# Sixteen of the 32 output-projection units are placed between the attention items of a one-layer decoder block

## The chip, the cores and the metric

The kernel runs on all 8 cores of one Trainium2 chip. The metric is the device time of the slowest core in microseconds (us). There are four tiles of 128 query rows; two cores share a tile, and each of the two computes all of its attention and its own half of the 2048 columns of the last matrix product. The cores don't exchange data.

## The reference

```python
mod = silu(c) @ w_ada + b_ada
shift1, scale1, gate1, shift2, scale2, gate2 = split(mod, 6)
h = rms_norm(x, norm1_g) * (1 + scale1) + shift1
fq, fk, fv, fz, nq, kc, vc, ksl, vsl, kw, vw, gz = split(h @ w_in)
# 8 heads with a forget gate, causal:
p = softmax(fq @ fk.T * 128**-0.5 + (c_i - c_j));  o_fox = p @ fv
# 8 heads with three branches: compressed, selected, window:
o_nsa = g0 * o_cmp + g1 * o_slc + g2 * o_win
x = x + gate1 * (concat(o_fox, o_nsa) @ w_out)
h = rms_norm(x, norm2_g) * (1 + scale2) + shift2
x = x + gate2 * (relu(h @ w_up) ** 2 @ w_down)
```

SEQ is 512, D is 2048, the heads are 128 wide, the hidden width of the MLP is 8192, everything is float32.

## The kernel before

**Pieces.** All weights arrive as pieces of 128 x 1024 float32 (0.52 MB), in one fixed stream of 505 pieces that SyncE (SP) issues in order. A piece of a product's weights is a *unit*. ScalarE copies it, rounded, into `w_hi` (`split_hi`, L340), VectorE writes the rest into `w_lo` (`split_lo`, L346), and TensorE multiplies three times per half, hi\*hi, lo\*hi and hi\*lo (L450 to L452): six 512-column matmuls per unit. `w_hi` and `w_lo` have three buffers (`HL`), so the split of unit n waits until unit n-3 is done. A piece of `w_ada` (an *ada* piece) is instead multiplied by one column of silu(c) and accumulated; sixteen make a *section* of the modulation vector, which 8 one-column matmuls then sum over partitions (`section_sums`, L438). The pieces land in a ring of 6 slots (`w_raw`), and from the first unit of the output projection on in 13 more, in key and value memory that attention has finished with (`keys_values`); SP waits for a slot's last user before it issues the next load into it, and a list of guards frees each of the 13.

**Phases.** Each phase is a block; all engines meet between blocks. The front phase projects keys, values and queries. `phase_attention` runs 24 *items*: item 0 to 7 are the heads of the first group, item 8 to 23 are head (i-8)//2 with branch (i-8)%2. Every engine runs a loop over i = 0 ... 26 written out by hand, in which an item is spread over three turns:

- TensorE in turn i: `scores(i)` (mask matmul L1172, scores L1183, into product bank i % 2), the extra transposes and small products of `TASKS` that `AT` puts there, `turn(i-2)` (four transposes of the probabilities, L1190), `values(i-3)` (L1206), and in turn 20 and 22 the compressed branch (L1214). Turns 1 to 6 also hold the 16 units of the compression network.
- VectorE: `maximum(i)` (L1407), then `normalise(i-1)`: clamp (L1412), reciprocal (L1414) and a 128x512 multiply by 1/sum, for items 8 to 23 by the branch's gate too (L1419, L1422). In turns 12, 14 and 15 it also makes the compressed branch's softmax (L1431 to L1461).
- ScalarE: `exp(i)` (L1302), `copy(i-2)` of the transposed probabilities (L1309), and reads of the tasks' banks.
- The output comes out in four groups of four heads (`OUT_AT` = turns 6, 10, 20, 26), split into `o_hi` and `o_lo`.

The last ada section (16 pieces) is done there as well: ScalarE multiplies one piece per turn by its column (`scale_late`, L383; 14 of them in turns 10 to 23), GpSimd (POOL) adds them up (`accumulate_late`, L393 and L396); the last two fall in the next phase.

`phase_out` then does the output projection: 4 blocks of 512 columns (product bank 0 to 3) times 8 units, in the order block by block. Between them gate1 is spread over the partitions (diagonal matrices on VectorE L1662, product with ones L1571, read L1607), and after each block VectorE multiplies by the gate (L1672), POOL adds x (L1738), ScalarE squares and sums (L1603). After the 32nd unit come the last section's sums, the second norm, the transposes and the first 8 units of the up product; `phase_mlp` does the other 120 up units and 64 down units.

Of the kernel before, what the change touches and what calls it, by code (L numbers as in the profile page):

```python
# [22 lines left out]
P = 128  # L23
# [72 lines left out]
UNIT_END = UNIT_DOWN + FT  # L96

# [25 lines left out]
def weight_stream():  # L123
# [9 lines left out]
    left = [("ada", a) for a in range(PER * ADA1, POOL_FIRST)]  # L133
# [18 lines left out]
def sums_before():  # L152
# [3 lines left out]
    for q in range(HALF_SECTIONS, POOL_ADA):  # L156
# [58 lines left out]
ATTENTION_LIMIT = load_limit(PLACE["ada", POOL_EARLY - 1] + 1)  # L215
# [47 lines left out]
def lay_out(inputs):  # L263
# [16 lines left out]
    for e in range(2):  # L280
        out = own_first(w["w_out"][0], e, 1).reshape(KT // 2, 2, P, 4, 512).transpose(3, 0, 2, 1, 4).reshape(32, P, PIECE)
        up = own_first(w["w_up"][0], e, 0).reshape(KT // 2, 2, P, 16, 512).transpose(3, 0, 2, 1, 4).reshape(128, P, PIECE)
# [31 lines left out]
def load_pieces(sp, A, s, first, last, guards=()):  # L314


    for i in range(first, last):
        kind, x = STREAM[i]
        if BEFORE[i] is not None:
            before, y = STREAM[BEFORE[i]]  # L320
            if before == "ada" and y >= POOL_FIRST:
                sp.wait_ge(s.pool_used, y - POOL_FIRST + 1)
# [55 lines left out]
def scale_late(nc, act, s, first, last):  # L378

    for a in range(first, last):  # L380
        i, k = PLACE["ada", a], a % PER
        landed(act, s, i)
        nc.scalar.activation(s.slots[SLOT[i]], s.slots[SLOT[i]], ACT.Copy, scale=s.c_col[:, 3, k:k + 1]).then_inc(s.late_scaled, 1)  # L383


def accumulate_late(nc, pool, s, first, last):

    for a in range(first, last):
        j, k = divmod(a - POOL_FIRST, PER)
        piece, acc = s.slots[SLOT[PLACE["ada", a]]], s.acc_late[:, j]  # L390
        pool.wait_ge(s.late_scaled, a - POOL_FIRST + 1)
        if k == 0:
            nc.gpsimd.tensor_copy(acc, piece).then_inc(s.pool_used, 1)  # L393
        else:
            pool.wait_ge(s.pool_used, a - POOL_FIRST)
            nc.gpsimd.tensor_tensor(acc, acc, piece, ALU.add).then_inc(s.pool_used, 1)  # L396


def late_section(nc, dve, s, j):
# [4 lines left out]
    nc.vector.tensor_tensor(s.late[:, q, 8 * half:8 * half + 8], s.mb[2][:, 8 * j:8 * j + 8], s.cols[:, 0, b:b + 8],  # L404
# [3 lines left out]
def vector_stream(nc, dve, s, first, last):  # L408

    for i in range(first, last):  # L410
# [3 lines left out]
        elif x < POOL_FIRST:  # L414
# [4 lines left out]

def section_sums(nc, pe, s, q):  # L420

    j = q - 1
    if j < POOL_ADA:
        pe.wait_ge(s.ada_used, last_of(q) + 1)
    else:
        pe.wait_ge(s.pool_used, PER * (j - POOL_ADA + 1))
# [8 lines left out]
    else:  # L435
        acc = s.acc[:, q % 2] if j < POOL_ADA else s.acc_late[:, j - POOL_ADA]
        for t in range(8):
            mm = nc.tensor.matmul(s.mb[2][:, 8 * j + t:8 * j + t + 1], acc[:, t * P:(t + 1) * P], s.ones[:, 0:1],  # L438
# [104 lines left out]
def phase_front(nc, A, s, sb):  # L543
    with ExitStack() as ctx:
# [207 lines left out]
        def _(pe):  # L752
# [67 lines left out]
            section_sums(nc, pe, s, POOL_ADA)  # L820
# [3 lines left out]
        def _(dve):  # L824
# [177 lines left out]
            late_section(nc, dve, s, POOL_ADA - 1)  # L1002
# [5 lines left out]
def phase_attention(nc, A, s):  # L1008


    with ExitStack() as ctx:
# [13 lines left out]
        kn, kst = sb("cmp_keys", [64, 2, HD]), sb("cmp_stats", [64, 4])  # L1025
# [15 lines left out]
        aux_ready, turned, turned_read, cs_read = sem("fox_aux_ready"), sem("turned"), sem("turned_read"), sem("cmp_scores_read")  # L1041
        c_v, c_e, c_pad = sem("cmp_vector"), sem("cmp_exp"), sem("cmp_pad")
# [12 lines left out]
        SCALE_AT = range(10, 10 + POOL_EARLY - POOL_FIRST)  # L1055
        CMP_AT = {20: 0, 22: 1}
        OUT_AT = {6: 0, 10: 1, 20: 2, 26: 3}

        def await_task(eng, t):
# [874 lines left out]
```

## Time and profile before

| | |
|---|---|
| three timed runs | 988.4, 994.3, 1008.5 us, median 994.3 us |
| profiled execution | 988.3 us |
| its span on the slowest core (core 2) | 986.5 us |
| outside the span | 1.8 us |
| spans of the eight cores | 973.4 to 986.5 us |
| busy: TensorE, VectorE, ScalarE, POOL | 896.1, 766.6, 528.5, 118.9 us |
| moved from memory | 272.98 MB, mean 277 GB/s |

The busy time of an engine is a sum over phases with different limits. All times of the trace are counted from the start of the core's span, so that the phases can be found by them: attention runs from about 484 to 617 us, the output projection from 618 to 674 us, then follow norm and transposes, and the up and down products from 681 us to the end.

### The profile page before, as it was taken

What the parts mean: (1) busy time and instruction counts of PE and PEld (TensorE: products, weight loads), DVE (VectorE), ACT (ScalarE), POOL (GpSimd) and SP (SyncE); (2) the same over time, 40 slices, a digit from 0 to 9 for tenths busy, and PEclk for the clock granted to TensorE, in tenths of its full rate; (3) what the DMA queues carried; (4) which work ended last, traced back from release to release, by engine and by line L of the source; (5) the groups of instructions that cost most, each with busy time, mean ns of one, the idle gap of its engine ahead of it and who ended that gap; (6) DMA issues with size and microseconds to landing.
All of it is one profiled execution on the core that took longest, in us unless ns stands there. A gap on an engine that the chain in (4) does not pass through costs nothing. (4 is left out here: it accounts for less than half of the span.)

```text
span 986.5 us, 11190 instructions; the slowest of 8 cores (973.4 to 986.5 us)
## 1 busy us (share of the span) xinstructions
PE 896.1 (91%) x4023; PEld 722.3 (73%) x4032; DVE 766.6 (78%) x858; ACT 528.5 (54%) x768; POOL 118.9 (12%) x78
## 2 busy tenths in 40 slices
PE   0789999999998999998867679898999999999997
PEld 0778888888887878786656567566788888777776
DVE  1668666778869788888688686788788788888887
ACT  4333324331434343343555666667677777777775
POOL 0000000000000000000197056210101111110000
PEclk9998787779999999999988899999888888999999
DMA  8879895989977999998744594797899999999992
GB/s 275 296 234 317 289 292 163 326 252 335 320 254 225 323 322 332 312 325 279 248 142 154 163 299 160 251 321 253 261 322 320 321 316 322 325 333 337 330 338 83
DMA packets 75175, 272.98 MB, mean 277 GB/s; under 512 B 8390, under 2 KB 9033, under 8 KB 74608
## 3 DMA queue, kind: packets, MB, share of 16 engines
q1 hardware_dynamic: 75024, 272.15, 85.6%
q8 instruction: 32, 0.52, 0.2%
q14 instruction: 23, 0.19, 0.1%
q0 software_dynamic: 96, 0.12, 0.0%
HBM read 271.59 MB, written 0.52 MB: 276 GB/s over the span
## 5 line engine op out<-in xcount | busy, mean ns | idle before, releaser
L340 ACT ACTIVATE w_hi<-w_raw 128x1024 fp32r<-128x1024 f32 x177 | 185.9, 1059 | 217.3 <-DMA w_raw<-in_weights 124.5
L346 DVE TENSOR_TENSOR w_lo<-w_raw,w_hi 128x1024 fp32r<-128x1024 f32 x177 | 227.4, 1295 | 90.0 <-ACT w_hi L340 88.1
L346 DVE TENSOR_TENSOR w_lo<-keys_values,w_hi 128x1024 fp32r<-128x1024 f32 x150 | 190.8, 1282 | 36.2 <-ACT w_hi L340 33.8
L340 ACT ACTIVATE w_hi<-keys_values 128x1024 fp32r<-128x1024 f32 x150 | 158.7, 1060 | 55.3 <-PE product_bank L452 55.1
L450 PE MATMUL product_bank<-w_hi,act_hi 128*128 128x512 f32 x384 | 161.3, 420 | 12.3 <-DVE w_lo L346 7.1
L374 DVE SCALAR_TENSOR_TENSOR ada_acc<-w_raw,c_col,ada_acc 128x1024 f32<-128x1024 f32 x125 | 160.1, 1281 | 8.5 <-DMA w_raw<-in_ada 2.8
L452 PE MATMUL product_bank<-w_hi,act_lo 128*128 128x512 f32 x384 | 159.1, 414 | 0.0
L451 PE MATMUL product_bank<-w_lo,act_hi 128*128 128x512 f32 x384 | 158.8, 413 | 0.0
L450 PE MATMUL product_bank<-w_hi,o_hi 128*128 128x512 f32 x320 | 139.2, 435 | 10.2 <-DVE w_lo L346 5.1
L452 PE MATMUL product_bank<-w_hi,o_lo 128*128 128x512 f32 x320 | 133.2, 416 | 0.0
L451 PE MATMUL product_bank<-w_lo,o_hi 128*128 128x512 f32 x320 | 133.1, 416 | 0.0
L450 PEld LDWEIGHTS product_bank<-w_hi,act_hi 128*128 128x128 f32 x384 | 78.4, 204 | 32.5 <-DVE w_lo L346 10.9
L450 PEld LDWEIGHTS product_bank<-w_hi,o_hi 128*128 128x128 f32 x320 | 65.8, 206 | 36.9 <-DVE w_lo L346 19.7
L452 PEld LDWEIGHTS product_bank<-w_hi,act_lo 128*128 128x128 f32 x384 | 78.2, 204 | 16.8
L451 PEld LDWEIGHTS product_bank<-w_lo,act_hi 128*128 128x128 f32 x384 | 78.5, 204 | 15.8
L452 PEld LDWEIGHTS product_bank<-w_hi,o_lo 128*128 128x128 f32 x320 | 65.9, 206 | 14.0
L451 PEld LDWEIGHTS product_bank<-w_lo,o_hi 128*128 128x128 f32 x320 | 66.0, 206 | 12.0 <-issue 1.0
L450 PE MATMUL product_bank<-w_hi,u_hi 128*128 128x512 f32 x128 | 51.2, 400 | 0.1
L452 PE MATMUL product_bank<-w_hi,u_lo 128*128 128x512 f32 x128 | 50.2, 393 | 0.0
L451 PE MATMUL product_bank<-w_lo,u_hi 128*128 128x512 f32 x128 | 50.2, 392 | 0.0
L1858 POOL TENSOR_TENSOR relu<-relu 128x512 f32<-128x512 f32 x16 | 26.0, 1626 | 197.6 <-ACT relu L1802 197.6
L656 ACT ACTIVATE keys_values<-product_bank 128x512 f32<-128x512 f32 (+1 forms) x36 | 17.2, 501 | 48.9 <-PE product_bank L452 48.8
(252 smaller groups left out, 1203.0 us busy)
## 6 DMA issues: line engine op xcount, KB each, us to landing
w_raw<-in_weights SPq DMA_DIRECT2D x177, 512.0 KB, 6.6
keys_values<-in_weights SPq DMA_DIRECT2D x150, 512.0 KB, 6.4
w_raw<-in_ada SPq DMA_DIRECT2D x145, 512.0 KB, 7.1
front_work<-in_ada SPq DMA_DIRECT2D x12, 512.0 KB, 8.3
keys_values<-in_ada SPq DMA_DIRECT2D x12, 512.0 KB, 8.2
keys_values<-in_x SPq DMA_DIRECT2D x4, 1024.0 KB, 11.6
act_slots<-in_ada SPq DMA_DIRECT2D x7, 512.0 KB, 19.0
tabs<-in_tabs SPq DMA_DIRECT2D x1, 640.0 KB, 7.4
```

Of the source, the lines that this page charges most:

```text
L340: nc.scalar.activation(s.w_hi[:, n % HL], s.slots[SLOT[i]], ACT.Copy).then_inc(s.w_hi_ready, 1)
L346: nc.vector.tensor_tensor(s.w_lo[:, n % HL], s.slots[SLOT[i]], s.w_hi[:, n % HL].bitcast(F32), ALU.subtract).then_inc(s.w_lo_ready, 1)
L374: nc.vector.scalar_tensor_tensor(out=s.acc[:, q % 2], in0=s.slots[SLOT[i]], scalar=c, in1=s.acc[:, q % 2], op0=ALU.mult, op1=ALU.add).then ...
L450: nc.tensor.matmul(out, a_hi, b_hi, start=start, stop=False)
L451: nc.tensor.matmul(out, a_hi, b_lo, start=False, stop=False)
L452: return nc.tensor.matmul(out, a_lo, b_hi, start=False, stop=stop)
L656: copy = nc.scalar.activation(out, s.gb[m][:, c], ACT.Copy)
L1858: nc.gpsimd.tensor_tensor(v, v, v, ALU.mult).then_inc(sq_done, 1)
```

## The change

- The 32 units of the output projection have a new order (`OUT_ORDER`): first units 0 to 3 of all four column blocks (they need heads 0 to 7 only), then units 4 to 7 of all four.
- The first 16 are done inside the attention loop, one at the end of each of TensorE's turns 11 to 26. Their results stand in misc banks 0, 3, 2, 1. Bank 0 is needed again for the last group of heads, so ScalarE copies that partial result to SBUF in turn 15 (`out_kept_half`), and VectorE adds it back in `phase_out`. `phase_out` does the other 16.
- The last ada section goes to VectorE, one multiply-accumulate per piece (L392 of the new kernel) in turns 10 to 25; ScalarE's and POOL's part in it is gone. Its pieces alternate with the units in the stream.
- VectorE keeps clamp and reciprocal, and for items 8 to 23 multiplies the 128x1 column by the gate; the 128x512 multiply is ScalarE's (`normalise`, L1333 of the new kernel), between `copy(i-2)` and what else the turn holds.
- Gate and transposes in `phase_out` use other banks. SP may issue 17 more pieces before the end of attention (`ATTENTION_LIMIT` 318 instead of 301).

```diff
+OUT_ORDER = [(nb, u) for half in range(2) for nb in range(4) for u in range(4 * half, 4 * half + 4)]
+OUT_EARLY = 16
...
         if n == UNIT_OUT + AHEAD:
-            out += [("ada", a) for a in range(POOL_FIRST, PER * ADA)]
+            out += [("ada", a) for a in range(LATE_FIRST, LATE_FIRST + 2)]
+        elif UNIT_OUT + AHEAD < n <= UNIT_OUT + AHEAD + LATE_END - LATE_FIRST - 2:
+            out.append(("ada", LATE_FIRST + 2 + n - UNIT_OUT - AHEAD - 1))
...
+def accumulate_late(nc, dve, s, a):
...
+        nc.vector.scalar_tensor_tensor(out=acc, in0=piece, scalar=c, in1=acc, op0=ALU.mult, op1=ALU.add).then_inc(s.late_used, 1)
...
-        SCALE_AT = range(10, 10 + POOL_EARLY - POOL_FIRST)
+        LATE_AT = range(10, 10 + LATE_END - LATE_FIRST)
+        W_OUT_AT = {11 + k: k for k in range(OUT_EARLY)}
+        KEEP_AT = 15
...
-            accumulate_late(nc, pool, s, POOL_FIRST, POOL_EARLY)
...
+            def out_unit(k):
+
+                nb, u = OUT_ORDER[k]
+                if u == 0:
+                    pe.wait_ge(o_lo, 2 if nb < 3 else 3)
+                    if nb == 1:
+                        await_task(pe, TASK["keys", 3])
+                    if nb == 2:
+                        await_task(pe, TASK["cmp_probs", 1])
+                row_unit(nc, pe, s, UNIT_OUT + k, [s.mb[0] if nb == 0 else out_own_bank(s, nb)], s.o_hi, s.o_lo, 2 * u,
+                         u == 0, u == 3 and nb == 0)
...
+                if i in W_OUT_AT:
+                    out_unit(W_OUT_AT[i])
...
+            def normalise(i):
+                act.wait_ge(*((r_ready, 2 * i + 2) if i < FOX else (r_gated, i - FOX + 1)))
+                nc.scalar.activation(p[:, i % 3, :], p[:, i % 3, :], ACT.Copy, scale=rinv[:, 1, i % 2:i % 2 + 1]).then_inc(pn_ready, 1)
...
+                if i == KEEP_AT:
+                    act.wait_ge(s.unit_used, UNIT_OUT + 4)
+                    nc.scalar.activation(s.out_kept_half[:, :], s.mb[0][:, :], ACT.Copy).then_inc(s.out_kept, 1)
...
-            for nb in range(NB):
-                for u in range(8):
-                    row_unit(nc, pe, s, UNIT_OUT + 8 * nb + u, [s.gb[nb]], s.o_hi, s.o_lo, 2 * u, u == 0, u == 7)
+            for i in range(OUT_EARLY):
+                nb, u = OUT_ORDER[OUT_EARLY + i]
+                row_unit(nc, pe, s, UNIT_OUT + OUT_EARLY + i, [out_own_bank(s, nb)], s.o_hi, s.o_lo, 2 * u,
+                         nb == 0 and u == 4, u == 7)
```

On TensorE, turn 23, the last one with scores, and turn 24, before the change (product bank 1 takes the scores, misc bank 0 the values):

```order
L1172 MATMUL product_bank1<-mask_bf,ident_bf 128x512
L1183 MATMUL product_bank1<-kT,nqrT 128x512
L1190 MATMUL product_bank3<-base_consts,probs 128x128 x4
L1206 MATMUL misc_bank0<-probsT,keys_values 128x128 x4
L1190 MATMUL product_bank2<-base_consts,probs 128x128 x4
L1206 MATMUL misc_bank0<-probsT,keys_values 128x128 x4
```

The same turns after it:

```order
L1182 MATMUL product_bank1<-mask_bf,ident_bf 128x512
L1193 MATMUL product_bank1<-kT,nqrT 128x512
L1200 MATMUL product_bank3<-base_consts,probs 128x128 x4
L1218 MATMUL misc_bank0<-probsT,keys_values 128x128 x4
L452 MATMUL misc_bank1<-w_hi,o_hi 128x512
L453 MATMUL misc_bank1<-w_lo,o_hi 128x512
L454 MATMUL misc_bank1<-w_hi,o_lo 128x512
L452 MATMUL misc_bank1<-w_hi,o_hi 128x512
L453 MATMUL misc_bank1<-w_lo,o_hi 128x512
L454 MATMUL misc_bank1<-w_hi,o_lo 128x512
L1200 MATMUL product_bank2<-base_consts,probs 128x128 x4
L1218 MATMUL misc_bank0<-probsT,keys_values 128x128 x4
```

A unit of six matmuls now stands at the end of the turn, ahead of the next turn's work.

On VectorE, turn 14 before the change (the last two rows belong to the compressed softmax):

```order
L1407 TENSOR_REDUCE neg_max<-product_bank0 128x1
L1412 TENSOR_SCALAR row_inv<-row_sum 128x1
L1414 RECIPROCAL row_inv<-row_inv 128x1
L1422 TENSOR_SCALAR probs<-probs,row_inv,gates 128x512
L1446 TENSOR_TENSOR cmp_probs<-cmp_probs,tabs 128x256 x2
L1448 TENSOR_REDUCE cmp_soft<-cmp_probs 128x8
```

The same turn after it:

```order
L1440 TENSOR_REDUCE neg_max<-product_bank0 128x1
L1447 TENSOR_SCALAR row_inv<-row_sum 128x1
L1449 RECIPROCAL row_inv<-row_inv 128x1
L1454 TENSOR_TENSOR row_inv<-row_inv,gates 128x1
L1479 TENSOR_TENSOR cmp_probs<-cmp_probs,tabs 128x256 x2
L1481 TENSOR_REDUCE cmp_soft<-cmp_probs 128x8
L351 TENSOR_TENSOR w_lo<-keys_values,w_hi 128x1024
L392 SCALAR_TENSOR_TENSOR keys_values<-keys_values,c_col 128x1024
```

The 128x512 multiply is a 128x1 multiply now, and two operations on 128x1024 stand at the end.

## Rows read from the trace of the kernel before

**Rows 1.** Stretches: us; busy (count) of PE, PEld, DVE, ACT, POOL; clock; DMA share, GB/s

```profile
563.60:617.00 53.40, 45.32 (x274) 34.80 (x277) 39.48 (x70) 36.13 (x65) 31.63 (x14) 0.94 0.66 217
618.00:673.70 55.70, 50.64 (x200) 36.41 (x201) 46.24 (x38) 39.35 (x45) 12.09 (x5) 1.00 0.92 299
697.70:844.00 146.30, 146.20 (x578) 120.78 (x579) 117.14 (x100) 105.29 (x112) 17.53 (x11) 0.81 0.97 312
844.00:986.50 142.50, 136.85 (x591) 105.34 (x590) 122.40 (x103) 103.02 (x103) 8.48 (x5) 0.99 0.87 290
```

**Rows 2.** TensorE in order of time, turn 17: start, duration, line, output<-inputs

```profile
581.18 0.38 PE L1172 MATMUL product_bank<-mask_bf,ident_bf 128*128 128x512 bf16 x1
581.39 1.02 PE L1183 MATMUL product_bank<-kT,nqrT 128*128 128x512 f32 x2
582.25 0.60 PE L1190 MATMUL product_bank<-base_consts,probs 128*128 128x128 f32 x4
582.69 1.06 PE L1206 MATMUL misc_bank<-probsT,keys_values 128*128 128x128 f32 x8
583.58 0.38 PE L1172 MATMUL product_bank<-mask_bf,ident_bf 128*128 128x512 bf16 x1
```

**Rows 3.** TensorE in order of time: first unit, 17th unit, end of the output projection

```profile
618.28 0.47 PE L450 MATMUL product_bank<-w_hi,o_hi 128*128 128x512 f32 x1 [1.68 <-PEq L1011]
...
648.71 0.50 PE L450 MATMUL product_bank<-w_hi,o_hi 128*128 128x512 f32 x1 [0.22 <-DVE w_lo L346]
...
651.56 0.39 PE L450 MATMUL product_bank<-w_hi,o_hi 128*128 128x512 f32 x1
...
652.92 0.41 PE L450 MATMUL product_bank<-w_hi,o_hi 128*128 128x512 f32 x1
...
673.70 1.84 PE L438 MATMUL misc_bank<-ones,keys_values 128*128 128x1 f32 x16
```

**Rows 4.** Groups of instructions of VectorE and ScalarE, 563.6 to 617 us

```profile
L1422 DVE TENSOR_SCALAR probs<-probs,row_inv,gates 128x512 f32<-128x512 f32 x14 | 16.5, 1181 | 0.5
L1407 DVE TENSOR_REDUCE neg_max<-product_bank 128x1 f32<-128x512 f32 x13 | 8.9, 684 | 7.3 <-PE product_bank L1183 7.3
L1302 ACT ACTIVATE probs<-product_bank,neg_max 128x512 f32<-128x512 f32 x13 | 9.0, 691 | 14.0 <-DVE neg_max L1407 13.9
L1309 ACT ACTIVATE probsT<-product_bank 128x512 f32<-128x512 f32 x15 | 8.9, 595 | 1.0 <-PE product_bank L1190 1.0
```

**Rows 5.** VectorE and POOL in order of time

```profile
568.67 2.35 DVE L1422 TENSOR_SCALAR probs<-probs,row_inv,gates 128x512 f32<-128x512 f32 x1
568.38 2.35 POOL L396 TENSOR_TENSOR keys_values<-keys_values,w_raw 128x1024 f32<-128x1024 f32 x1 [1.80 <-ACT w_raw L383]
581.61 2.33 DVE L1452 TENSOR_SCALAR cmp_soft<-cmp_soft 128x8 f32<-128x8 f32 x1
587.73 0.14 DVE L1412 TENSOR_SCALAR row_inv<-row_sum 128x1 f32<-128x1 f32 x1
589.55 0.55 DVE L1422 TENSOR_SCALAR probs<-probs,row_inv,gates 128x512 f32<-128x512 f32 x1
```

**Rows 6.** Costliest groups of the whole span, by line

```profile
L340 ACT ACTIVATE w_hi<-keys_values 128x1024 fp32r<-128x1024 f32 x150 | 158.7, 1060 | 55.3 <-PE product_bank L452 55.1
L346 DVE TENSOR_TENSOR w_lo<-keys_values,w_hi 128x1024 fp32r<-128x1024 f32 x150 | 190.8, 1282 | 36.2 <-ACT w_hi L340 33.8
L374 DVE SCALAR_TENSOR_TENSOR ada_acc<-w_raw,c_col,ada_acc 128x1024 f32<-128x1024 f32 x125 | 160.1, 1281 | 8.5 <-DMA w_raw<-in_ada 2.8
```

**Rows 7.** ScalarE: the nearest row to a 128x512 SBUF scaling

```profile
L1628 ACT ACTIVATE xn<-keys_values,stats 128x512 f32<-128x512 f32 x1 | 0.7, 723 | 0.2 <-DVE stats L1698 0.2
```

**Rows 8.** Chain that ended last, 840 to 900 us: start, us, what

```profile
866.99 0.92 issue
...
879.20 0.93 issue
```

**Rows 9.** Core 7 in one stretch of Rows 1

```profile
697.70:844.00 146.30, 144.98 (x626) 109.31 (x625) 128.83 (x109) 112.72 (x121) 20.41 (x13) 1.00 0.98 329
```

More of the change, by code:

```diff
@@ L132, in weight_stream @@
         out += [("ada", third[x]) for x in range(lo, hi)] + [("w", n)]
-    left = [("ada", a) for a in range(PER * ADA1, POOL_FIRST)]
+    left = [("ada", a) for a in range(PER * ADA1, LATE_FIRST)]
     cost = list(itertools.accumulate(unit_cost(unit) for unit in ORDER[SECOND:]))
@@ L155, in sums_before @@
     out = {}
-    for q in range(HALF_SECTIONS, POOL_ADA):
+    for q in range(HALF_SECTIONS, LATE_ADA):
         i = PLACE["ada", last_of(q)]
@@ L320, in load_pieces @@
             before, y = STREAM[BEFORE[i]]
-            if before == "ada" and y >= POOL_FIRST:
-                sp.wait_ge(s.pool_used, y - POOL_FIRST + 1)
+            if before == "ada" and y >= LATE_FIRST:
+                sp.wait_ge(s.late_used, y - LATE_FIRST + 1)
             else:
@@ L375, in accumulate @@
                                        op0=ALU.mult, op1=ALU.add).then_inc(s.ada_used, 1)
[L378 to L396, printed above, removed]
+def accumulate_late(nc, dve, s, a):
+    i, (j, k) = PLACE["ada", a], divmod(a - LATE_FIRST, PER)
+    piece, acc, c = s.slots[SLOT[i]], s.acc_late[:, j], s.c_col[:, 3, k:k + 1]
+    landed(dve, s, i)
+    if k == 0:
+        nc.vector.tensor_scalar(acc, piece, c, None, ALU.mult).then_inc(s.late_used, 1)
+    else:
+        dve.wait_ge(s.late_used, a - LATE_FIRST)
+        nc.vector.scalar_tensor_tensor(out=acc, in0=piece, scalar=c, in1=acc, op0=ALU.mult, op1=ALU.add).then_inc(s.late_used, 1)
 def late_section(nc, dve, s, j):
@@ L435, in section_sums @@
     else:
-        acc = s.acc[:, q % 2] if j < POOL_ADA else s.acc_late[:, j - POOL_ADA]
+        acc = s.acc[:, q % 2] if j < LATE_ADA else s.acc_late[:, j - LATE_ADA]
         for t in range(8):
-            mm = nc.tensor.matmul(s.mb[2][:, 8 * j + t:8 * j + t + 1], acc[:, t * P:(t + 1) * P], s.ones[:, 0:1],
+            mm = nc.tensor.matmul(bank[:, 8 * j + t:8 * j + t + 1], acc[:, t * P:(t + 1) * P], s.ones[:, 0:1],
                                   start=True, stop=True)
@@ L1202, in values @@
                     pe.wait_ge(hid_read, 2)
+                if first and four == 3:
+                    pe.wait_ge(s.out_kept, 1)
                 out = out_bank(four)[:, (h % 4) * P:(h % 4 + 1) * P]
@@ L1480, in _ @@
                 if 1 <= i <= ITEMS:
-                    normalise(i - 1)
+                    inverse(i - 1)
                 if i in OUT_AT:
@@ L1910, in build @@
             phase_front(nc, A, s, keep)
-        with nc.sbuf_tensor("o_hi", [P, KT, P], F32R) as o_hi, nc.sbuf_tensor("o_lo", [P, KT, P], F32R) as o_lo:
-            s.o_hi, s.o_lo = o_hi, o_lo
+        with nc.sbuf_tensor("o_hi", [P, KT, P], F32R) as o_hi, nc.sbuf_tensor("o_lo", [P, KT, P], F32R) as o_lo, nc.sbuf_tensor(
+                "out_kept_half", [P, 512], F32) as out_kept_half:
+            s.o_hi, s.o_lo, s.out_kept_half = o_hi, o_lo, out_kept_half
             phase_attention(nc, A, s)
```

132 lines of the change are left out of this document (72 added, 60 removed).

## Prediction

> **What bounds the kernel now.** I read the table of stretches first [rows 1]. From 697.7 us to the end TensorE is busy for 283.0 of 288.8 us, so nothing but its own matmuls sets the pace there; in the up product at full clock the chain of waits shows 12.2 us from the break at one block of 8 units to the next [rows 8]. DMA moves 312 to 329 GB/s meanwhile [rows 1, 9], 1.6 us per piece, with up to 19 pieces ahead. So the up and down products keep their length, and the whole time follows the moment at which they begin. That moment is set by two stages before them: the output projection (TensorE busy 50.6 of 55.7 us) and the attention turns 11 to 26 (45.3 of 53.4 us, clock 0.94) [rows 1]. The second is where something is to be had: TensorE waits there, VectorE is busy for 39.5 us, and much of that is not its own work. A multiply of 128x512 that takes 0.55 us alone takes 1.18 us on average [rows 4, 5], and a 128x8 operation, whose 128x1 relative takes 0.14, takes 2.33 us [rows 5]. One such multiply begins at 568.67 inside a POOL addition that began at 568.38, and ends with it [rows 5].
>
> The trace shows thus that the two engines block each other. The Trainium skill, page "SBUF — State Buffer", section "Who interferes with whom", says the same as a rule: a VectorE operation in a 2-port mode and a GpSimd operation exclude each other for the whole instruction. By that rule the trace agrees, and it names what the change removes besides moving units: with POOL silent after the rotations the whole block goes away, while an operation of VectorE with two SBUF inputs, as the new ones are, has nothing left to collide with.
>
> **The output projection, a gain.** The 32 units run from 618.28 to 673.70, 55.4 us; the last 16 of them take 673.70 - 648.71 = 25.0 us [rows 3]. A unit without a wait is 652.92 - 651.56 = 1.36 us [rows 3], 16 are 21.8, so the two column blocks of the second half carry 3.2 us of waits, 1.6 each, around gate multiply, addition of x and square. After the change 16 units hold all four column blocks and the four gate broadcasts. I take 21.8 for the units, 4 x 1.6 = 6.4 for the blocks less 1.6, since the last block's closing work already follows the last unit today, 4 x 0.86 = 3.4 for the broadcasts (two float32 matmuls of 512 columns, as in a score, 582.25 - 581.39 [rows 2]), 1.0 for waits on them, and 0.7 for adding the kept partial result, one 128x512 operation with a PSUM input, like the maximum's 0.68 [rows 4]. Sum 31.7. The saving is 55.4 - 31.7 = **23.7 us**. Bounds: were there no waits at all, 21.8 + 3.4 + 0.7, it would be 29; were the 16 units to take what the first 16 take today, 648.71 - 618.28 = 30.4, plus two more blocks, 33.6, it would be 22.
>
> **The attention turns, a loss.** TensorE's own work per turn, back to back at full clock, is 583.58 - 581.18 = 2.40 us: scores 1.07, transposes 0.44, values 0.89 [rows 2]. Turns 11 to 26 hold 13 scores, 15 transposes, 16 values: 13.9 + 6.6 + 14.2 = 34.7 us. The extra tasks there (keys, compressed scores, probabilities and values) are some 60 small matmuls by the same rates; I put 5.5 us, an estimate from the row of 8 matmuls in 0.89 [rows 2]. Together 40.2 us. Sixteen units add 16 x 1.36 = 21.8, and 0.07 each for a slower first matmul, 23.0. So TensorE needs 63.2 us where the stretch now takes 53.4 less its last 0.4: **+10.2 us** even if it never waits.
>
> Will it wait? Its turn becomes 2.40 + 1.43 = 3.8 us. VectorE's turn: maximum 0.68, three 128x1 operations of 0.14 and what lies between them, 0.5, `split_lo` 1.28, accumulation 1.28 [rows 4 to 6], 3.7 us. ScalarE's: exponential 0.69 and the read of its sum, 0.9 together, copy 0.6 [rows 4], the new scaling 0.72 [rows 7], `split_hi` 1.06 [rows 6], 3.3 us. So TensorE is the longest by a tenth only. Where it is not: turns 12, 14, 15, in which VectorE also has the compressed softmax. Its dozen operations are 9 us in the trace, 5 without POOL's blocking [rows 5]. In turn 12 TensorE has its compressed scores too, in turn 13 two sets of keys, so most of these 5 us have cover; I leave 1.5. In turn 20 VectorE waits for `o_hi`, with a split and an accumulation queued behind it, but the unit that this split feeds is two turns on, 7.6 us. Nothing feeds TensorE sooner than that: scores and probabilities are used two turns later, and the loads run 19 pieces ahead at 1.6 us each while a turn takes two in 3.8 us. That is why I don't take the waits of `phase_out`, whose splits come one unit apart. I put **3.8 us** for all waits: 1.5, another 1.5 for the two output splits, 0.8 for the end, where VectorE still has `o_lo` and a split to do when TensorE has finished its last unit. Sum of the stage **+14.0**. Bounds: +8, if the shorter queue of VectorE also helps turns 0 to 10, which hold ten more of the moved multiplies; +24, if TensorE waits as much as in `phase_out`, 55.4 over 32 x 1.36 + 1.8 = 45.3, a factor of 1.22 on 63.2.
>
> The new scaling on ScalarE costs 0.72 where VectorE needs 0.55 alone [rows 5, 7]. The Trainium skill, page "Perfetto Trace Analysis", section "Optimizing Scalar/DVE Operations", would keep it on VectorE, as a mode that is faster there, unless VectorE is saturated. By that rule VectorE's turn would be 3.7 + 0.55 - 0.14 = 4.1 us, more than TensorE's 3.8; so here the rule's exception applies, and the sum stays.
>
> **Edits at nothing.** The copy of bank 0 in turn 15 is one ScalarE operation of 0.6 us beside 0.5 us of free time; if that cover were missing it would delay a split that is two turns early. The other gate and transpose banks cost nothing, as each is read before it is written again. Moving x's load doesn't change it: it lands some 8 us into `phase_out`, and POOL's first addition would now come at about that time instead of 25 us in; uncovered it costs 1 to 2 us, within the 22 of the bound.
>
> **The sum.** -23.7 + 14.0 = **-9.7 us**. On the profiled execution, 988.3 us (span 986.5 and 1.8 outside it), that gives 978.6. The median of the runs shown is 994.3, 0.6% above it, and gives 984.6. I forecast between the two, **981 us**.
>
> **Rivals.** (a) *The low clock falls elsewhere.* From 697.7 to 844 us core 2 has a granted clock of 0.81, between the two levels 1.2 and 2.4 GHz; before and after it has 1.00, or nearly, with the same matmuls, and core 7 has 1.00 throughout [rows 1, 9]. Core 2 issues 578 matmuls in it and core 7 626, so the stretch costs 146.3 x (1 - 578/626) = 11.2 us. If a denser attention stage draws part of this stretch into itself, or if it doesn't occur on the slowest core, up to 11 us more are won: 988.3 - 9.7 - 11.2 = **967 us**. Core 7's span, 973.4 against 986.5 us, speaks for that size. Nothing says which way it goes: were the clock low to the end, the last 142.5 us would cost 142.5 x (1 - 578/626) = 10.9 us more, **990 us**.
> The Trainium skill, page "TensorE: Matmul & The Clock Gate", Part 1 on the HAM clock gate, has a peak-current limit of 13/16 that holds a whole die while the load lasts. By that rule the low clock would last to the end, the 990 us just named. The trace disagrees: core 2 is back at 0.99 after 844 us under the same load, and core 7 has 1.00 throughout [rows 1, 9].
> (b) *The turn becomes a chain; slower.* If scores, maximum, exponential, inverse, scaling, transposes, copy, values of one item were waited for in the turn rather than two turns on, a turn would be the sum and the unit: 1.07 + 0.68 + 0.9 + 0.5 + 0.72 + 0.44 + 0.6 + 0.89 + 1.43 = 7.2 us. Between that and the forecast's 4 us lie 5.6 to 6; thirteen turns of 6 us and three short ones of 2.8 make 86.4 us, +33.4, net +9.7: **998 us**; thirteen of 7.2 make +49, net +25: 1014. It decides from the point at which a turn lasts longer than (53.0 + 23.7)/16 = 4.8 us. For it speaks that VectorE is within a tenth of TensorE, with four dependent small operations ahead of the split in a strict order; against it the two turns of slack.
> (c) *The stage fills without loss.* With POOL gone VectorE stops delaying the maxima, TensorE never waits, and turns 0 to 10 gain: -29 + 8 = -21, **967 us**.
> (d) *The gain doesn't arrive.* The products begin earlier, but loads can't follow, and the 19 pieces run dry. 1.6 us a piece against 12.2/8 = 1.52 a unit at full clock drains one piece in 20 units, 9 of 19 in 184 units, which speaks against it; **987 us**.
>
> **How the numbers follow.** Forecast with its bounds, 972 to 988: 0.5. (a) 0.12 on its faster side, 0.03 with the clock low to the end; (c) 0.11; (d) 0.09; (b) 0.15. A change of 2%, 20 us, is about what a measurement of this kernel can tell from no change. Faster by more than that needs (a) or (c) in full: 0.22. Slower by more than that needs the far part of (b): 0.10. Within: 0.68. The range that leaves out half of (b) and the ends of (a) and (c) is 963 to 997.
>
> **What would show it.** In the profile after: POOL has no 128x1024 additions between the rotations and the up product. The accumulator operations of 128x8 and 128x1 take 0.14 to 0.2 us throughout. Turns 12 to 23 are 3.8 to 4.1 us apart, and their idle time on TensorE is under 10%. From the first score of turn 11 to the end of the last unit in attention there are 65 to 68 us, and 29 to 33 us from the next unit to the section sums. The up product begins 8 to 14 us earlier. Wrong would be: turns over 4.8 us with TensorE waiting for `w_lo` or the scaled probabilities; or an up product that begins earlier and ends no earlier.

## The result, and the profile after

The changed kernel takes **1006.1 us** (median of 4 runs, 1003.4 to 1008.7) where the kernel before takes 994.5 in the same rounds (4 runs, 988.4 to 1008.5). The ratio of the times is **1.015, 95% interval 1.008 to 1.023**: slower, clearly apart from no change, while the interval leaves open whether by more than 2%. Later rounds gave 1003.3 and 983.5 us, ratio 1.016 (1.005 to 1.027). The forecast was 981 us, with 963 to 997 as its range; it was wrong in sign and outside the range.

The profiled execution took 1004.1 us. Its slowest core is not the one to compare stages on, so the first view is that of the cores: span and mean granted clock.

```profile
core 2: 984.7 us, clock 0.945
...
core 5: 1002.4 us, clock 0.891
core 6: 1000.3 us, clock 0.913
```

Core 2 is the one that [rows 1] showed before. It had the low clock in the last products then and doesn't now, so below a stage is compared by itself, up to the moment at which the up product begins. These are its stretches: us; busy (count) of PE, PEld, DVE, ACT, POOL; clock; DMA share; GB/s.

```profile
481.70:563.48 81.78, 56.33 (x320) 43.36 (x318) 52.58 (x75) 49.66 (x89) 42.96 (x30) 0.87 0.45 147
563.48:650.42 86.94, 71.20 (x374) 51.80 (x371) 54.51 (x100) 45.36 (x82) 0.00 (x0) 0.94 0.66 217
653.64:681.84 28.20, 26.96 (x104) 19.15 (x105) 24.72 (x24) 20.96 (x26) 5.44 (x3) 1.00 0.91 301
...
697.00:844.00 147.00, 144.55 (x618) 108.16 (x617) 128.33 (x111) 111.21 (x120) 20.28 (x12) 1.00 0.97 324
```

Against [rows 1]: turns 11 to 26 take 87 us instead of 53, an increase of 34 where the forecast had 14. The clock there is 0.94, the same as before. In them VectorE is busy 54.5 and ScalarE 45.4 of 86.9 us, TensorE 71.2: no engine is full. The 16 units left in `phase_out` take 28.2 us instead of 55.4 for 32. The last products run at 324 GB/s (312 and 329 before [rows 1, 9]). POOL is at 0.00 in the turns, as the change says.

Each core enters attention at its own moment, so the sum is made on medians of the 8 cores, each term being the difference of two median moments (turn 11 begins 2.7 us ahead of its first unit in the trace of the changed kernel, and 53.0 us ahead of the last value in that of before). From the first score of attention to turn 11: 81.9 us (77.2 before); from there to the end of the last attention work on TensorE 87.8 (53.0); on to the section sums 32.7 (57.1); on to the up product 8.8 (7.6). The up product begins 211.2 us into attention instead of 194.9, and at 696.0 us instead of 680.2. That is **15.8 us later**, and as the products after it are as long as before, it is the loss. The times of the slowest cores differ by 11.6 us and, in the later rounds, 19.8, because they also depend on which cores had the low clock. Core by core the 87.8 is 87.1 to 87.2 us on the six cores with a clock of 0.94 or 0.95 there, and 89 on the two with 0.81.

Now why a turn is long. TensorE in turn 18 (start, duration, line, output<-inputs), the answer to [rows 2]. TensorE is a turn ahead of the other two engines, whose rows at the same time, further down, are their turn 17:

```profile
600.74 0.39 PE L1182 MATMUL product_bank<-mask_bf,ident_bf 128*128 128x512 bf16 x1
600.97 1.02 PE L1193 MATMUL product_bank<-kT,nqrT 128*128 128x512 f32 x2
603.73 0.66 PE L1277 MATMUL misc_bank<-base_consts,cmp_probs 128*128 128x128 f32 x4 [1.74 <-ACT windows L1368]
604.34 0.66 PE L1200 MATMUL product_bank<-base_consts,probs 128*128 128x128 f32 x4
604.83 1.06 PE L1218 MATMUL misc_bank<-probsT,keys_values 128*128 128x128 f32 x8
605.64 0.48 PE L452 MATMUL misc_bank<-w_hi,o_hi 128*128 128x512 f32 x1
...
607.10 0.39 PE L1182 MATMUL product_bank<-mask_bf,ident_bf 128*128 128x512 bf16 x1
```

The turn is 607.10 - 600.74 = 6.4 us. The unit itself costs what was forecast (605.64 to 607.10). TensorE waits for ScalarE. ScalarE at the same time:

```profile
601.94 0.69 ACT L1328 ACTIVATE probs<-product_bank,neg_max 128x512 f32<-128x512 f32 x1 [3.09 <-DVE neg_max L1440]
602.52 0.19 ACT L1328 ACTIVATION_READ_ACCUMULATOR probs<-product_bank,neg_max 128x1 f32 x1
602.62 0.59 ACT L1339 ACTIVATE probsT<-product_bank 128x512 f32<-128x512 f32 x1
603.09 0.58 ACT L1368 ACTIVATE windows<-misc_bank 64x512 f32<-64x512 f32 x1
603.57 0.71 ACT L1333 ACTIVATE probs<-probs,row_inv 128x512 f32<-128x512 f32 x1
604.18 1.05 ACT L345 ACTIVATE w_hi<-keys_values 128x1024 fp32r<-128x1024 f32 x1
```

ScalarE does nothing for 3.09 us until VectorE has the maximum. And VectorE:

```profile
601.22 0.68 DVE L1440 TENSOR_REDUCE neg_max<-product_bank 128x1 f32<-128x512 f32 x1
601.82 0.14 DVE L1447 TENSOR_SCALAR row_inv<-row_sum 128x1 f32<-128x1 f32 x1
602.00 0.16 DVE L1449 RECIPROCAL row_inv<-row_inv 128x1 f32<-128x1 f32 x1
602.20 0.16 DVE L1454 TENSOR_TENSOR row_inv<-row_inv,gates 128x1 f32<-128x1 f32 x1
605.26 1.23 DVE L351 TENSOR_TENSOR w_lo<-keys_values,w_hi 128x1024 fp32r<-128x1024 f32 x1 [2.91 <-ACT w_hi L345]
606.41 1.28 DVE L392 SCALAR_TENSOR_TENSOR keys_values<-keys_values,c_col 128x1024 f32<-128x1024 f32 x1
607.60 0.68 DVE L1440 TENSOR_REDUCE neg_max<-product_bank 128x1 f32<-128x512 f32 x1
```

VectorE stands still for 2.91 us until ScalarE has `w_hi`. Each waits for the other once a turn, and nothing else is in it. The next maximum isn't late because of its scores: in the whole stretch it waits 0.6 us for TensorE (7.3 in [rows 4]). It stands in VectorE's queue behind a split that needs this turn's `split_hi`, which stands in ScalarE's queue behind this turn's exponential, which needs this turn's maximum. Read by starts, as consecutive operations overlap by some 0.1 us: maximum 0.72, exponential with its read 0.68, copy 0.47, bank read 0.48, scaling 0.61, `split_hi` 1.08, `split_lo` 1.15, accumulation 1.19, sum **6.38 us**, and 5.9 in a turn without a bank read. From turn 14 on, the maxima of core 2 are 5.91 or 6.38 to 6.40 us apart. Over the stretch, the groups (count; busy us, mean ns; idle us ahead of them and what ended it):

```profile
L351 DVE TENSOR_TENSOR w_lo<-keys_values,w_hi 128x1024 fp32r<-128x1024 f32 x10 | 12.2, 1225 | 21.4 <-ACT w_hi L345 21.4
...
L1200 PE MATMUL product_bank<-base_consts,probs 128*128 128x128 f32 x60 | 10.0, 291 | 14.0 <-ACT probs L1333 13.8
L1328 ACT ACTIVATE probs<-product_bank,neg_max 128x512 f32<-128x512 f32 x13 | 8.9, 687 | 36.9 <-DVE neg_max L1440 36.9
L1440 DVE TENSOR_REDUCE neg_max<-product_bank 128x1 f32<-128x512 f32 x13 | 8.9, 685 | 0.6 <-PE product_bank L1193 0.6
```

In the kernel before there were no units in these turns. By the code VectorE's queue held nothing, in a regular turn, that waits for what ScalarE does after the exponential, so the ring didn't exist.

### The profile page after: what moved, and what is told of

The parts are those of the page before. It is cut to its first block and busy times, and to the rows that moved or that the text cites. A ratio compares the mean times of both kernels' runs of the same rounds, so it can differ in the third digit from the quotient of the medians.

```text
span 1002.4 us, 11227 instructions; the slowest of 8 cores (984.7 to 1002.4 us)
## 1 busy us (share of the span) xinstructions
PE 914.2 (91%) x4032; PEld 734.7 (73%) x4032; DVE 754.5 (75%) x867; ACT 526.5 (53%) x777; POOL 79.5 (8%) x62
## 5 line engine op out<-in xcount | busy, mean ns | idle before, releaser
L351 DVE TENSOR_TENSOR w_lo<-w_raw,w_hi 128x1024 fp32r<-128x1024 f32 x175 | 224.3, 1291 | 97.6 <-ACT w_hi L345 96.1
L345 ACT ACTIVATE w_hi<-keys_values 128x1024 fp32r<-128x1024 f32 x152 | 161.1, 1061 | 53.2 <-PE product_bank L454 50.9
L452 PE MATMUL product_bank<-w_hi,o_hi 128*128 128x512 f32 x264 | 116.2, 440 | 6.5 <-PEq L1013 2.8
L454 PE MATMUL product_bank<-w_hi,o_lo 128*128 128x512 f32 x264 | 112.3, 425 | 0.0
L453 PE MATMUL product_bank<-w_lo,o_hi 128*128 128x512 f32 x264 | 112.2, 425 | 0.0
L452 PEld LDWEIGHTS product_bank<-w_hi,act_hi 128*128 128x128 f32 x384 | 77.9, 203 | 32.6 <-DVE w_lo L351 11.2
L452 PEld LDWEIGHTS product_bank<-w_hi,o_hi 128*128 128x128 f32 x264 | 55.9, 212 | 25.4 <-DVE w_lo L351 12.0
L454 PEld LDWEIGHTS product_bank<-w_hi,o_lo 128*128 128x128 f32 x264 | 56.0, 212 | 11.8
L453 PEld LDWEIGHTS product_bank<-w_lo,o_hi 128*128 128x128 f32 x264 | 56.2, 213 | 10.2 <-issue 0.5
L1328 ACT ACTIVATE probs<-product_bank,neg_max 128x512 f32<-128x512 f32 x24 | 16.5, 690 | 66.9 <-DVE neg_max L1440 66.8
L1898 POOL TENSOR_TENSOR relu<-relu 128x512 f32<-128x512 f32 x16 | 26.0, 1625 | 194.9 <-ACT relu L1842 194.9
```

Of the source, the lines that this page charges most:

```text
L345: nc.scalar.activation(s.w_hi[:, n % HL], s.slots[SLOT[i]], ACT.Copy).then_inc(s.w_hi_ready, 1)
L351: nc.vector.tensor_tensor(s.w_lo[:, n % HL], s.slots[SLOT[i]], s.w_hi[:, n % HL].bitcast(F32), ALU.subtract).then_inc(s.w_lo_ready, 1)
L452: nc.tensor.matmul(out, a_hi, b_hi, start=start, stop=False)
L453: nc.tensor.matmul(out, a_hi, b_lo, start=False, stop=False)
L454: return nc.tensor.matmul(out, a_lo, b_hi, start=False, stop=stop)
L1328: nc.scalar.activation(p[:, i % 3, :], s.gb[i % 2][:, :], ACT.Exp, bias=nmax[:, i % 2:i % 2 + 1], accum_out=rsum[:, i % 2:i % 2 + 1]).then ...
```

## The experiments

**Theory: the loop.** A turn's length is the sum of that ring. **Rivals:** an engine is full (work); the scaled probabilities' way through ScalarE (handoff); TensorE's lower clock.

Beside the times, each experiment is read by two measures that depend little on which cores had the low clock: *stretch*, from turn 11 to the end of the last attention work on TensorE, and *up*, the moment at which the up product begins, both from medians of the 8 cores of the profiled execution; and *like cores*, the median span of the cores of all runs whose mean clock was above 0.93, and of those between 0.90 and 0.93. Each ratio is taken against the kernel before in the same rounds. None of the ratios is clearly beyond 2% either way.

**1. Accumulation ahead of the split** (`e1_acc_first`), VectorE's order alone:

```diff
+                if i in LATE_AT:
+                    accumulate_late(nc, dve, s, LATE_FIRST + i - LATE_AT[0])
                 for u in splits_at(i):
                     split_lo(nc, dve, s, UNIT_CMP + u)
-                if i in LATE_AT:
-                    accumulate_late(nc, dve, s, LATE_FIRST + i - LATE_AT[0])
```

> On VectorE, the late accumulation of a turn stands ahead of the turn's split_lo instead of behind it; nothing else changes. Theory (loop): in the changed kernel a turn lasts 5.9 us because VectorE's split_lo waits some 2.4 us for ScalarE's split_hi, and the next maximum, which ScalarE's next exponential waits for, stands behind split_lo and a 1.28 us accumulation. With the accumulation inside that wait, the loop loses it: turns 4.6 to 4.8 us, the attention stretch (turn 11 to the last unit) 70 us instead of 87, the whole 15 to 18 us less, about 990 us. Rival (work): an engine is simply full, and as the sum of work is the same, turns stay at 5.9 us and the time at 1006 us. Rival (clock): the loss comes from TensorE's lower granted clock in the attention, which this edit doesn't touch: no change.

Measured: 989.7 us, ratio to the kernel before 1.003 (0.999 to 1.006); stretch 74.4. VectorE, one turn:

```profile
600.50 0.68 DVE L1440 TENSOR_REDUCE neg_max<-product_bank 128x1 f32<-128x512 f32 x1
...
601.56 1.28 DVE L392 SCALAR_TENSOR_TENSOR keys_values<-keys_values,c_col 128x1024 f32<-128x1024 f32 x1
604.55 1.23 DVE L351 TENSOR_TENSOR w_lo<-keys_values,w_hi 128x1024 fp32r<-128x1024 f32 x1 [1.71 <-ACT w_hi L345]
605.69 0.68 DVE L1440 TENSOR_REDUCE neg_max<-product_bank 128x1 f32<-128x512 f32 x1
```

The same operations, and the turn goes from 6.38 to 5.19 us, by the accumulation's 1.19. The expected 4.6 to 4.8 is the turn without a bank read; the stretch came out 4 us longer than the expected 70. The accumulation had cost 13 us (stretch 87.8 to 74.4; like cores 989.5 to 976.2) while VectorE was idle for a third of the time. Work as a rival is out. The granted clock of core 2 in the stretch also rose, from 0.94 to 1.00, but it can't be the cause: in the changed kernel 0.81 instead of 0.94 costs 2 us of the stretch, not 13.

**2. Split and accumulation behind the next maximum** (`e2_skew`). This cuts the ring:

```diff
                 if i < ITEMS:
                     maximum(i)
                 if 1 <= i <= ITEMS:
                     inverse(i - 1)
+                if i > SKEW:                  # SKEW = 11
+                    behind_maximum(i - 1)     # split_lo, accumulate_late of turn i-1
```

> On VectorE, from turn 12 on, split_lo and the late accumulation of a turn stand behind the next turn's maximum and inverse instead of ahead of them. Theory (loop): the loop through both engines is cut, since the next maximum no longer waits for split_hi; a turn is then what the fullest engine needs, 3.8 to 4.3 us; the attention stretch 62 to 67 us, the whole 20 to 25 us below the changed kernel's 1006, 981 to 986 us. Rival (work): VectorE or TensorE full, turns 5.9 us, 1006 us. Rival (TensorE starved by the later split_lo, one turn of slack instead of two): turns of 5 us with TensorE waiting for w_lo, 995 us.

Measured: 981.2 us, ratio 0.996 (0.991 to 1.000); stretch **64.5**, up at 672.3. Core 2's stretch:

```profile
564.12:628.62 64.50, 64.25 (x374) 48.85 (x371) 54.03 (x100) 45.62 (x82) 0.00 (x0) 1.00 0.86 284
```

TensorE is busy 64.25 of 64.50 us; the prediction had 63.2 as its least and 67 with waits. So its sum was right for a kernel whose queues don't close a ring, and the ring cost 23 us. The clock is 1.00 here too. The loop's number held; the starving rival did not show.

**3. Less work for TensorE** (`e4_two_products`). The third product of each of the 16 units, `o_lo` by `w_hi`, is left out, so that part of the result is missing:

```diff
-                row_unit(nc, pe, s, UNIT_OUT + k, ...)
...
+                for kk in range(2):
+                    nc.tensor.matmul(bank[:, :], s.o_hi[:, 2 * u + kk, :], wh[:, kk, :], ...)
+                    mm = nc.tensor.matmul(bank[:, :], s.o_hi[:, 2 * u + kk, :], wl[:, kk, :], ...)
```

> The 16 output units in the attention issue two of their three products each (o_lo by w_hi is left out there, so that part of the result is missing), 0.45 us less of TensorE's work in a turn; splits, loads and all waits stay. Theory (loop): TensorE isn't in the loop, so turns stay at 5.8 to 5.9 us and the time within 2 us of 1006. Rival (TensorE sets the turn, by its work or by a lower clock): 0.45 us less in each of 16 turns, 7 us less or more where the clock was low, 999 us.

Measured: 1004.1 us (4 runs, 994.7 to 1009.4), ratio 1.019 (1.010 to 1.027); stretch 87.0, up at 696.6, like cores 990.0 and 1002.5 (changed kernel 989.5 and 1000.3). A third of the unit's and a tenth of the turn's matmul time is gone and nothing is gained: the maxima of core 2 are still 5.9 or 6.4 us apart.

**4. VectorE normalises again** (`e3_norm_dve`), with the `normalise` of the kernel before:

> The changed kernel with the probabilities normalised by VectorE again, gate included, as in the kernel before; units and late section as changed. Theory (loop): the scaling's 0.61 us leaves ScalarE's part of the loop, and VectorE's 0.55 us falls ahead of its wait for split_hi, so that it is hidden; turns 5.3 us, 7 to 9 us less, about 998 us. Rival (handoff): the probabilities' way through ScalarE is what TensorE waits for, turns 4 to 4.5 us, 985 us or less. Rival (VectorE full): 0.5 us more in each turn, 6.4 us, 1014 us.

Measured: 992.1 us, ratio 1.009 (1.004 to 1.013); stretch 79.7, 8.1 less, turns of 5.3 and 5.8 us (5.3 expected). That is the loop's size: the scaling leaves ScalarE's part of the ring and falls into VectorE's wait. A full VectorE would have lost time, and were the way of the probabilities through ScalarE the cause, turns would have fallen to 4.5 us or less: both rivals are out. The time, 6 us below the expected 998, also showed something not expected: turns 0 to 10 took 77.6 us instead of 81.9, so the scaling on ScalarE costs 4.3 us there. TensorE's transposes in those turns waited 3.3 us for ScalarE's scaling in the changed kernel, 0.1 in this one:

```profile
L1200 PE MATMUL product_bank<-base_consts,probs 128*128 128x128 f32 x36 | 6.2, 297 | 3.3 <-ACT probs L1333 3.3
```
```profile
L1200 PE MATMUL product_bank<-base_consts,probs 128*128 128x128 f32 x36 | 6.0, 294 | 0.1
```

**5. Each part on the kernel before.** The late section on VectorE alone (`b1_late_dve`, its diff in part), and the scaling on ScalarE alone (`b2_norm_act`):

```diff
-                if i in SCALE_AT:                       # ScalarE; and POOL's additions
-                    scale_late(...)
+                if i in SCALE_AT:                       # VectorE
+                    accumulate_late(nc, dve, s, ...)    # scalar_tensor_tensor from the piece
```

> The kernel before, with one part of the change alone: the last modulation section is accumulated by VectorE (turns 10 to 23 and the first two units of the output projection), not scaled by ScalarE and added by POOL. Theory: the mutual blocking of the two engines goes (VectorE's 128x512 scaling falls from 1.2 to 0.55 us), VectorE's turn is 0.68 + 0.5 + 0.55 + 1.28 = 3.0 us, near the 3.3 us of today, and there is no split in these turns, so no loop; the attention stretch gets 0 to 4 us shorter, the time 984 to 990 beside 988. Rival (the late section on VectorE is itself what costs the changed kernel its turns): the stretch grows by up to 1.28 us a turn, 18 us, 1005 us.

Measured: **978.9 us** (4 runs, 970.2 to 983.1, too few for a ratio with an interval) beside 988.6; like cores 966.7 and 976.2 against 975.2 and 986.6. Up at 674.5. The time from attention's start to the first unit of `phase_out` fell from 131.9 to 126.0 us, with the multiply of [rows 4] at 546 ns instead of 1181 and the maximum no longer waiting:

```profile
L1405 DVE TENSOR_REDUCE neg_max<-product_bank 128x1 f32<-128x512 f32 x14 | 9.6, 683 | 0.1
L1420 DVE TENSOR_SCALAR probs<-probs,row_inv,gates 128x512 f32<-128x512 f32 x15 | 8.2, 546 | 0.5
```

So the mutual blocking was real. The edit is worth about 9 us, where a time at most 4 us shorter was expected. Not all of it need come from the blocking: the same edit takes 14 multiplies of 1.15 us off ScalarE in these turns, and no run separates the two. The late section is not what cost the changed kernel its turns; its accumulation cost time only where it stood in the ring.

> The kernel before, with another part of the change alone: ScalarE normalises the probabilities. In the changed kernel the turn 11 began 4 us later than before on the median core, and with VectorE normalising again it didn't. Theory: in turns 0 to 10 ScalarE is the engine with the most to do (three hidden-unit splits of 1.05 us in a turn beside exponential and copy), so the scaling there costs 4 to 5 us; in turns 11 to 26 there are no units, hence no loop, and ScalarE's 3.3 us turn gets 0.7 longer with the late scaling of 1.06 also on it, 0 to 8 us more. Time 992 to 1000 us beside 988. Rival (the 4 us come from the late section or the units, not from the scaling): 988 us or less, as VectorE gets freer.

Measured: 992.2 us, ratio 1.004 (0.998 to 1.010), no difference by itself; like cores 978.5 and 991.6, 3 to 5 us more than before; attention's start to the first unit 135.0 us instead of 131.9. It agrees with the 4.3 us of turns 0 to 10: some 5 us are lost up to turn 11, and 1 to 2 come back in the turns after it, where 0 to 8 more were expected.

**6. Best of both orders.** `e5_skew_hybrid` is experiment 2 with VectorE normalising items 0 to 9; `e6_skew_norm_dve` the same with all items:

> The changed kernel with split_lo and late accumulation behind the next turn's maximum, and with VectorE normalising items 0 to 9 while ScalarE normalises items 10 to 23. Theory: it keeps the short turns (64 to 66 us from turn 11 to the last unit) and gets back the 4 us that the scaling costs ScalarE in turns 0 to 10; the up product begins at 668 us on the median core instead of 672.3, 4 us less than with the order alone, about 977 us beside 988. Rival (the 4 us are not the scaling's): 981 us as with the order alone.

> The same order, with VectorE normalising all items: what ScalarE's scaling is worth once the loop is cut. Theory: VectorE's turn is then 0.69 + 0.5 + 0.55 + 1.22 + 1.28 = 4.2 us and what lies between, a few tenths above TensorE's 3.85, so turns of 4.2 to 4.5 us, the attention stretch 68 to 72 us instead of 64.5, the up product 4 us earlier by turns 0 to 10 and 4 to 7 us later by the others: 980 to 985 us. Rival (slack of the other turns takes it up, the scaling on ScalarE is worth nothing): 977 us as with the mixed form.

Measured: 977.5 us, ratio 0.991 (0.987 to 0.996), and 979.8, ratio 0.993 (0.988 to 0.997). Stretch 64.5 and 64.8, up at 667.8 and 670.6; like cores 963.2 and 965.5. The 4 us of turns 0 to 10 came back in both. My expectation of 68 to 72 for the second missed: with the scaling on VectorE the turn is no longer. Its queue has no waits in a turn of 610.05 - 606.25 = 3.80 us:

```profile
606.25 0.69 DVE L1441 TENSOR_REDUCE neg_max<-product_bank 128x1 f32<-128x512 f32 x1
606.86 0.14 DVE L1448 TENSOR_SCALAR row_inv<-row_sum 128x1 f32<-128x1 f32 x1
607.04 0.16 DVE L1450 RECIPROCAL row_inv<-row_inv 128x1 f32<-128x1 f32 x1
607.24 0.55 DVE L1459 TENSOR_SCALAR probs<-probs,row_inv,gates 128x512 f32<-128x512 f32 x1
607.70 1.22 DVE L351 TENSOR_TENSOR w_lo<-w_raw,w_hi 128x1024 fp32r<-128x1024 f32 x1
608.83 1.28 DVE L392 SCALAR_TENSOR_TENSOR keys_values<-w_raw,c_col,keys_values 128x1024 f32<-128x1024 f32 x1
610.05 0.69 DVE L1441 TENSOR_REDUCE neg_max<-product_bank 128x1 f32<-128x512 f32 x1
```

I had added durations, 4.2 us; the starts give 3.8, level with TensorE. Still, with the scaling of all items on VectorE the up product begins 2.8 us later than in `e5`, and like cores are 2.3 us slower. 1 us of that is a longer wait ahead of the output projection's second half (3.9 against 2.9); the rest is not explained.

**7. The ring shortened and cut on ScalarE's side**, with the changed kernel again beside them:

```diff
                 if i < ITEMS:
                     exp(i)
+                for u in splits_at(i) if i >= 12 else ():
+                    split_hi(nc, act, s, UNIT_CMP + u)
...
-                for u in splits_at(i):
+                for u in splits_at(i) if i < 12 else ():
                     split_hi(nc, act, s, UNIT_CMP + u)
```

That is `e7_hi_after_exp`. In `e8_hi_ahead_hybrid` the two added lines stand ahead of `exp(i)`, and VectorE normalises items 0 to 9.

> The changed kernel itself again, on the same chip and in the same rounds as the two orders tried beside it. Theory (loop): its turns depend on the order of the two engines' queues, not on the chip: regular turns of 6.4 us (maximum 0.69, exponential with its read 0.88, copy 0.59, scaling 0.72, split_hi 1.05, split_lo 1.22, accumulation 1.28), cores without a low-clock stretch in the last products 988 to 991 us, cores with one 11 us more, the whole 1000 to 1008 us. Rival (chip): another length here.

> The changed kernel with one edit on ScalarE: from turn 12 on split_hi stands directly behind the exponential instead of behind copy and scaling. VectorE's order stays. Theory (loop): copy 0.59 and scaling 0.72 leave the loop, what stays is 0.69 + 0.88 + 1.05 + 1.22 + 1.28 = 5.12 us a turn (5.1 to 5.3), the attention stretch 73 to 76 us instead of 87.8, the time about 990 us. Rival (the loop is VectorE's alone, the wait for split_hi only shifts work): 6 us or more a turn, 1003 us. Rival (the later scaling starves TensorE of probabilities): turns of 6 us, TensorE waiting for the scaled probabilities.

> The changed kernel with split_hi ahead of the exponential from turn 12 on (it needs only the unit of the turn before), and VectorE normalising items 0 to 9; VectorE's order stays. Theory: the loop is cut on ScalarE's side, as it was on VectorE's: turns of 3.8 to 4.3 us, the attention stretch 63 to 67 us, and w_lo is ready a turn earlier than with the cut on VectorE, so the 2.9 us gap ahead of the output projection's second half falls to 1.7 as before: 976 us, as fast as the best order so far or 1 us faster. Rival: split_hi ahead of the exponential delays it by the unit of the turn before and by its own 1.05 us, and the maximum of the next turn with it: turns of 4.6 to 5 us, 985 us.

Measured: the changed kernel 1003.3 us, stretch 87.2, like cores 988.6 and 1000.9. `e7`: 988.4 us, ratio 1.004 (1.000 to 1.007), stretch 74.5. Copy, bank read and scaling have left the ring, and the turn is 606.36 - 601.55 = 4.81 us:

```profile
601.55 1.23 DVE L351 TENSOR_TENSOR w_lo<-keys_values,w_hi 128x1024 fp32r<-128x1024 f32 x1 [1.34 <-ACT w_hi L345]
602.69 1.28 DVE L392 SCALAR_TENSOR_TENSOR keys_values<-keys_values,c_col 128x1024 f32<-128x1024 f32 x1
603.88 0.69 DVE L1442 TENSOR_REDUCE neg_max<-product_bank 128x1 f32<-128x512 f32 x1
...
606.36 1.22 DVE L351 TENSOR_TENSOR w_lo<-keys_values,w_hi 128x1024 fp32r<-128x1024 f32 x1 [1.34 <-ACT w_hi L345]
```

6.38 less copy 0.47, read 0.48 and scaling 0.61 is 4.82; the expected 5.1 to 5.3 was again a sum of durations. `e8`: **975.2 us** (11 runs, 967.5 to 976.7), ratio **0.992 (0.988 to 0.996)**; stretch 64.6, up at 669.0, like cores 961.3 and 972.7 against 974.5 and 986.2 before. It is below the kernel before by 0.8%, clearly apart from no change though under 2%, and below the changed one by 28 us in the same rounds, by the order of its queues and ten scalings that went back to VectorE.

Five orders of what is the same work in these turns (the changed kernel, 1, 2, `e7`, `e8`) give regular turns of 6.38, 5.19, 3.8, 4.81 and 3.8 us (the first two with a bank read), each the sum of what stands in the ring, or TensorE's own work once it is cut. That is shown. How much the changed idea is worth is less sure: on like cores `e5` is 3.5 us below `b1`, which has no units in attention and only 4 runs. If the parts add up, 8 to 9 of the 12 us that `e5` gains come from moving the late section to VectorE and 3.5 from moving units.

## Why the prediction was wrong, step by step

- **The output projection, -23.7 us: right in sum, by two misses of opposite sign.** The 16 units took 28.2 us on core 2 and 29.5 in the median, not 31.7: the 1.6 us of waits per block did not come twice. The wait ahead of them, which grew from 1.7 to 3.05, was in no term. With it the medians give 57.1 - 32.7 = 24.4 less.
- **TensorE's least in the attention, 63.2 us: right.** 64.25 busy in experiment 2.
- **The waits, 3.8 us: the step that failed.** The text said "Nothing feeds TensorE sooner than that", two turns on, and took no waits of `phase_out` for that. It looked at the slack of what TensorE uses and missed that the two other engines wait for each other within a turn. The stretch was 24 us longer than TensorE's own work (87.8 - 64), 20 more than put. On core 2 TensorE stood idle for 15.7 of these; the rest is that the same 374 matmuls took 71.2 us instead of 64.25, at a clock of 0.94 instead of 1.00, which lengthens no turn as long as the ring sets it. The prediction's own sign of being wrong was there: turns over 4.8 us, with TensorE waiting 13.8 us for the scaled probabilities. I had even listed the dependent "small operations ahead of the split in a strict order", but not what the split itself waits for and what is queued behind it.
- **Rival (b)** had the size, turns of 6 us and +33.4, at 0.15, but as another mechanism: score to values in one turn. The slack of two turns that was held against it is real, and experiment 2 shows it. The sign from which it decides, 4.8 us a turn, was right: `e7`, at 4.8, comes out level with the kernel before.
- **The scaling on ScalarE, priced as no loss: wrong, +4.7 us in turns 0 to 10** (4.3 of them gone in experiment 4). The bound there ran the other way (a gain by VectorE's shorter queue). The Trainium skill, page "Perfetto Trace Analysis", section "Optimizing Scalar/DVE Operations", would have kept the scaling on VectorE, where a faster mode is to be had, unless VectorE is saturated; I took the exception by adding durations. The runs agree with the rule in turns 0 to 10, where VectorE saves 4 us. In turns 11 to 26 it costs next to nothing there (64.8 against 64.5 us), but `e6`, with all of it on VectorE, ends 2.3 us behind `e5`.
- **From the section sums to the up product, not costed: +1.2 us.**
- **The sum.** 34.8 + 4.7 - 24.4 + 1.2 = +16.3 within attention and after, less 0.5 by an earlier start: 15.8, against -9.7.
- **POOL and VectorE: right.** No 128x1024 additions on POOL in the turns, small operations at 0.14 to 0.2 us, and `b1` puts a price of 9 us on that, together with the work taken off ScalarE, that I had only partly counted.
- **The low clock, rival (a): its size was right, 11.2 us;** on like cores of the kernel before the medians are 974.2 and 985.5, 11.3 apart. Its place did change in the changed kernel, but not for the better.
- **(c) and (d)** didn't occur: loads ran at 324 GB/s and the products kept their length.

## What to carry to other kernels

Where two engines each hold one in-order queue, follow a work item through both and back: if the last thing of this turn on one engine stands ahead of the first thing of the next, and depends on it by way of the other, the turn is the sum of the ring, however idle the engines look. Slack of buffers says nothing about it; the sign in a profile is two engines that wait for each other once a turn, each far from full. Before taking out work, try the order: put what waits behind the next item's first step, and price a queue by its starts, not by its durations.

## What the runs showed of the hardware

**The low clock comes in stretches, per pair of cores.** A core of the changed kernel that had it in the attention and in the last products:

```profile
565.82:654.70 88.88, 77.99 (x374) 57.29 (x371) 54.97 (x100) 45.45 (x81) 0.00 (x0) 0.81 0.68 214
700.00:860.00 160.00, 158.31 (x620) 129.22 (x619) 128.56 (x114) 113.79 (x123) 17.57 (x12) 0.81 0.96 305
```

Core 5's granted clock is 0.81 there, between the levels 1.2 and 2.4 GHz. Core 4's is 0.81 in both stretches too, while core 2 has 0.94 and 1.00. Counted by the three groups of mean clock used above (over 0.93, 0.90 to 0.93, below), the two cores of a pair (0 and 1, 2 and 3, 4 and 5, 6 and 7) were in the same group in all 101 recorded executions of the changed kernel and the experiments; the two pairs of each die agreed in 27 of them. The Trainium skill, page "TensorE: Matmul & The Clock Gate", Part 1, has a 13/16 limit for a whole die while the load lasts; the value 0.81 agrees, the whole die and the lasting don't. The trace of the kernel before says the same on one die: cores 4 and 5 had mean clocks of 0.914 and 0.916, cores 6 and 7 had 0.943. In the stretch of turns it costs little, 88.9 us against 86.9, since TensorE waits there anyway; in the last products it costs 11.3 on like cores.

In 4 of the first 5 recorded executions of the changed kernel, though not in the 4 of the later rounds, a pair had a mean clock below 0.90 and a span of 1002 to 1007 us; for the one that was profiled that means both stretches. Of the kernel before 3 of 25, 1 of 25 and 1 of 19 executions had cores below 0.90, and there it was all four cores of a die. Whether the order of work brings it on or the chip does, these runs leave open.
